# A mixture of 32 experts on one core: second layers one expert behind, the first matrix as one DMA in 64 KB runs

## The diff under test

The order on TensorE becomes first layer of expert x + 1, then second layer of expert x, throughout; one buffer is enough for the turned activation. A first matrix is dealt to the partitions eight rows at a time (64 KB per partition). It is loaded by one DMA, issued when the whole slot is free, and waited for as a whole; only the experts 0, 1 and 3 have it in halves and 2 and 31 in quarters. Up to expert 9 the queue issues the second matrix of expert e and then the first of e + 3; after that the second of e and then the first of e + 2. The last second matrix goes in quarters to the ring slot of the first matrix of expert 30. The parts of u are stored with the columns grouped as the gather reads them, so the gather's operand has no stride, and the operations that write the parts write with a stride.

```diff
-W1_LOADS, W1_ROWS = 2, 4
+W1_ROWS = KC
+CAUGHT_UP = 9
...
-        u_parts = area("u_parts").bitcast(BF16).rearrange("p (s t d) -> p s t d", s=3, t=TT)
+        u_parts = area("u_parts").bitcast(BF16).rearrange("p (s t k q) -> p s t k q", s=3, t=TT, k=KC)
+        parts_by_column = u_parts.rearrange("p s t k q -> p s t q k")
...
-            def load_w1(x, slot, j):
-                rows = slice(j * W1_ROWS * P, (j + 1) * W1_ROWS * P)
-                sp.dma_start(w1[slot][:, j * W1_ROWS:(j + 1) * W1_ROWS, :],
-                             w_exp_in[0, x, rows, :].rearrange("(p b) n -> p b n", b=W1_ROWS)).then_inc(w1_in[slot][j], 16)
+            def load_w1(x, slot, piece, pieces, landed):
+                rows = slice(piece * KC // pieces, (piece + 1) * KC // pieces)
+                sp.dma_start(w1[slot][:, rows, :],
+                             w_exp_in[0, x].rearrange("(p b) n -> p b n", b=W1_ROWS)[:, rows, :]).then_inc(landed, 16)
...
             def reload_w1(i, x, slot):
-                sp.wait_ge(w1_used, 3 * i - 4)
-                load_w1(x, slot, 0)
                 sp.wait_ge(h_ready[1], i - 1)
-                load_w1(x, slot, 1)
+                load_w1(x, slot, 0, 1, w1_in[slot])
...
-                with sp.Fori(0, EXPERTS - 4, 2) as e:
-                    reload_w1(i0 + e + 3, e + 3, 1)
-                    reload_w2(i0 + e + 1, e + 1)
-                    reload_w1(i0 + e + 4, e + 4, 0)
-                    reload_w2(i0 + e + 2, e + 2)
-                reload_w1(i0 + EXPERTS - 1, EXPERTS - 1, 1)
-                for e in range(EXPERTS - 3, EXPERTS):
-                    reload_w2(i0 + e, e)
+                sp.wait_ge(w1_used, 3 * i0 + 5)
+                load_w1(3, 1, 0, 2, w1_fourth_in[0])
+                sp.wait_ge(h_ready[1], i0 + 2)
+                load_w1(3, 1, 1, 2, w1_fourth_in[1])
+                with sp.Fori(0, (CAUGHT_UP - 1) // 2) as pair:
+                    e = 2 * pair + 1
+                    reload_w2(i0 + e, e)
+                    reload_w1(i0 + e + 3, e + 3, 0)
+                    reload_w2(i0 + e + 1, e + 1)
+                    reload_w1(i0 + e + 4, e + 4, 1)
+                reload_w2(i0 + CAUGHT_UP, CAUGHT_UP)
+                with sp.Fori(0, (EXPERTS - 4 - CAUGHT_UP - 1) // 2) as pair:
+                    e = 2 * pair + CAUGHT_UP + 1
+                    reload_w2(i0 + e, e)
+                    reload_w1(i0 + e + 2, e + 2, 0)
+                    reload_w2(i0 + e + 1, e + 1)
+                    reload_w1(i0 + e + 3, e + 3, 1)
...
+                reload_w2(i0 + EXPERTS - 2, EXPERTS - 2)
+                sp.wait_ge(h_ready[1], i0 + EXPERTS - 1)
+                for q in range(4):
+                    load_last_w2(q)
...
-                            ins = mm(psum[:, XT, k * SLOTS:(k + 1) * SLOTS], u_parts[:, s, t, rows],
+                            ins = mm(psum[:, XT, k * SLOTS:(k + 1) * SLOTS], u_parts[:, s, t, k, :],
                                      sel[:, t, :], start=(n == 0), stop=(n == 5))
...
-                with pe.Fori(0, EXPERTS // 2 - 2) as pair:
-                    e = 2 * pair + 2
-                    x = e + 2
-                    first_layer(i0 + x, g0 + x, 0, w1_in[0], even0 + pair + 2, added=i0 + e - 1, turned=i0 + x - 1,
-                                gates_of=i0 + e)
-                    output_bias(i0 + e)
-                    second_layer(i0 + e, 0)
...
+                with pe.Fori(0, EXPERTS // 2 - 3) as pair:
+                    e = 2 * pair + 3
+                    i = i0 + e
+                    first_layer(i + 1, 0, w1_in[0:1], evens + pair + 1, added=i - 1, turned=i)
+                    output_bias(i)
+                    second_layer(i, w2, w2_in, seconds + e + 1)
...
+                first_layer(i, 1, w1_last_in, r + 1, added=i - 2, turned=i - 1, following=False)
+                output_bias(i - 1)
+                second_layer(i - 1, w2, w2_in, seconds + EXPERTS - 1)
+                turn_act(i)
...
+                second_layer(i, w2_last, w2_last_in, r + 1)
```

More of the change, by code:

```diff
@@ L283, in build, with by_row @@
         w2 = ring[:, 2 * SLOT_W1:].rearrange("p (k n) -> p k n", k=KC)
+        w2_last = ring[:, 0:SLOT_W2].rearrange("p (k n) -> p k n", k=KC)
+        def by_row(t):
+            return u[:, t, :].rearrange("p (q k) -> p q k", k=KC)
         def chunk_ap(name):
@@ L311, in build @@
             sem("topv_ready"), sem("gexp_ready"), sem("picked_ready"), sem("routed"))
-        w1_in = [[sem(f"w1_in{s}{j}") for j in range(W1_LOADS)] for s in range(2)]
+        w1_in = [sem(f"w1_in{s}") for s in range(2)]
+        w1_first_in = [[sem(f"w1_first_in{s}{j}") for j in range(2)] for s in range(2)]
         w1_third_in = [sem(f"w1_third_in{q}") for q in range(4)]
+        w1_fourth_in = [sem(f"w1_fourth_in{j}") for j in range(2)]
+        w1_last_in = [sem(f"w1_last_in{q}") for q in range(4)]
         w2_in = [sem(f"w2_in{j}") for j in range(W2_LOADS)]
+        w2_last_in = [sem(f"w2_last_in{q}") for q in range(4)]
         wout_half_used, w1_used, w2_used = sem("wout_half_used"), sem("w1_used"), sem("w2_used")
@@ L413, in _, with load_w1_quarter, load_last_w2 @@
                 load_chunk(name)
-            def load_w1(x, slot, j):
-                rows = slice(j * W1_ROWS * P, (j + 1) * W1_ROWS * P)
-                sp.dma_start(w1[slot][:, j * W1_ROWS:(j + 1) * W1_ROWS, :],
-                             w_exp_in[0, x, rows, :].rearrange("(p b) n -> p b n", b=W1_ROWS)).then_inc(w1_in[slot][j], 16)
-            def load_third_w1(q):
+            def load_w1(x, slot, piece, pieces, landed):
+                rows = slice(piece * KC // pieces, (piece + 1) * KC // pieces)
+                sp.dma_start(w1[slot][:, rows, :],
+                             w_exp_in[0, x].rearrange("(p b) n -> p b n", b=W1_ROWS)[:, rows, :]).then_inc(landed, 16)
+            def load_w1_quarter(x, slot, q, landed):
+                load_w1(x, slot, q, 4, landed[q])
+            def load_last_w2(q):
                 j, half = divmod(q, 2)
-                rows = slice(j * W1_ROWS * P, (j + 1) * W1_ROWS * P)
-                sp.dma_start(w1[0][:, 2 * q:2 * q + 2, :],
-                             w_exp_in[0, 2, rows, :].rearrange("(p b) n -> p b n", b=W1_ROWS)[:, 2 * half:2 * half + 2, :])                     .then_inc(w1_third_in[q], 16)
+                rows = slice(j * W2_ROWS * P, (j + 1) * W2_ROWS * P)
+                sp.dma_start(w2_last[:, 2 * q:2 * q + 2, :],
+                             w_exp_out[0, EXPERTS - 1, rows, :].rearrange("(p b) n -> p b n", b=W2_ROWS)[:, 2 * half:2 * half + 2, :]) \
+                    .then_inc(w2_last_in[q], 16)
             def load_w2(e, j):
@@ L448, in one_round @@
                     sp.wait_ge(psum_full, full("rv1"))
-                    load_w1(0, 0, 0)
+                    load_w1(0, 0, 0, 2, w1_first_in[0][0])
                     sp.wait_ge(psum_full, full("rg1"))
-                    load_w1(0, 0, 1)
+                    load_w1(0, 0, 1, 2, w1_first_in[0][1])
                     sp.wait_ge(psum_full, full("pv1"))
                     sp.wait_ge(freed["dve"], drained("rg1"))
-                    load_w1(1, 1, 0)
+                    load_w1(1, 1, 0, 2, w1_first_in[1][0])
                     sp.wait_ge(psum_full, full("rT1"))
                     sp.wait_ge(rows_ready, 2)
-                    load_w1(1, 1, 1)
+                    load_w1(1, 1, 1, 2, w1_first_in[1][1])
                     sp.wait_ge(wout_half_used, 1)
@@ L464, in one_round @@
                     for x in range(2):
-                        for j in range(W1_LOADS):
-                            load_w1(x, x, j)
+                        for j in range(2):
+                            load_w1(x, x, j, 2, w1_first_in[x][j])
                     for j in range(W2_LOADS):
@@ L473, in one_round @@
                         sp.wait_ge(h_ready[1], i0 + 1)
-                    load_third_w1(q)
-                with sp.Fori(0, EXPERTS - 4, 2) as e:
-                    reload_w1(i0 + e + 3, e + 3, 1)
-                    reload_w2(i0 + e + 1, e + 1)
-                    reload_w1(i0 + e + 4, e + 4, 0)
-                    reload_w2(i0 + e + 2, e + 2)
-                reload_w1(i0 + EXPERTS - 1, EXPERTS - 1, 1)
-                for e in range(EXPERTS - 3, EXPERTS):
-                    reload_w2(i0 + e, e)
+                    load_w1_quarter(2, 0, q, w1_third_in)
+                sp.wait_ge(w1_used, 3 * i0 + 5)
[14 more added lines that the diff above has]
+                    reload_w2(i0 + e + 1, e + 1)
+                    reload_w1(i0 + e + 3, e + 3, 1)
+                for e in (EXPERTS - 4, EXPERTS - 3):
+                    reload_w2(i0 + e, e)
+                    if e == EXPERTS - 4:
+                        reload_w1(i0 + e + 2, e + 2, 0)
+                for q in range(4):
+                    if q < 3:
+                        sp.wait_ge(w1_used, 3 * (i0 + EXPERTS - 3) + q + 1)
+                    else:
```

(141 more changed lines are left out.)

31 lines of the change are left out of this document (12 added, 19 removed).

## What the kernel has to compute

```python
def expert_block(args):
    tok_b, gate_b, e = args
    xb = x_pad[tok_b]                       # tokens of expert e
    h = xb @ w1[e] + b1[e]                  # w1[e]: 1024 x 2048, 8.39 MB
    y = clamped_swiglu(h) @ w2[e] + b2[e]   # w2[e]: 1024 x 1024, 4.19 MB
    return y * gate_b[:, None]
...
out = jnp.zeros((T + 1, D)).at[buf_tok].add(y_blocks.reshape(-1, D))
```

## The kernel as it stood

| what | value |
|---|---|
| device time, median of 3 runs | 1104.07 us |
| the profiled execution: device time, span | 1105.47 us, 1103.7 us |
| TensorE busy | 1024.8 us (93%) |
| granted TensorE clock, mean | 0.995 |
| HBM read | 426.36 MB, 387 GB/s over the span |
| first-layer matmuls (L802) | 479.6 us busy, 53.3 us idle before them, 50.7 of it for the first matrices' DMA |
| second-layer matmuls (L866) | 226.0 us busy, 1.1 us idle before them |
| gather matmuls (L780), 48 per expert | 58.9 us busy |
| one expert on TensorE where nothing is late (first layers at 284.56 and 311.16) | 26.60 us |
| 600 to 980 us: DMA busy share, rate | 1.00, 431 GB/s |

### One profiled run, no edit

The page is one execution under the profiler, slowest core; times in us unless marked ns, Lnnn a source line. Parts: engine busy times, 40 slices in busy tenths (PEclk is TensorE's granted clock), DMA queues, the critical chain, the costliest instruction groups (busy, mean ns, idle before and its releaser), DMA issues.

```text
span 1103.7 us, 14152 instructions
## 1 busy us (share of the span) xinstructions
PE 1024.8 (93%) x5908; PEld 398.2 (36%) x5908; DVE 279.4 (25%) x567; ACT 135.3 (12%) x262; POOL 15.2 (1%) x27
## 2 busy tenths in 40 slices
PE   8999998999999999999999999999999999999995
PEld 4445544333333333332333333333333333332331
DVE  2264343112222212222122212222222112222123
ACT  2134132000101000000000000000000000000011
POOL 0120000000000000000000000000000000000000
PEclk9999999999999999999999999999999999999998
DMA  9941696999899999999999999999999999999963
GB/s 340 363 120 72 284 418 273 401 432 434 331 431 425 435 432 424 436 426 429 431 432 431 431 439 424 435 433 424 435 433 424 435 432 425 435 426 431 430 254 156
DMA packets 31605, 427.74 MB, mean 388 GB/s; under 512 B 4960, under 2 KB 5408, under 8 KB 14848
## 3 DMA queue, kind: packets, MB, share of 16 engines
q1 hardware_dynamic: 30656, 425.12, 91.3%
q0 software_dynamic: 768, 2.25, 0.8%
q10 hardware_dynamic: 160, 0.07, 0.0%
HBM read 426.36 MB, written 1.05 MB: 387 GB/s over the span
## 4 chain that ended last, share of the span: by engine, by line
PE 53%; DMA 43%; DVE 1%; SPq 1%; issue 1%; ACT 0%; DVEq 0%
DMA ring<-in_w_exp_in 42%; PE psum L802 19%; PE psum L866 12%; PE psum L558 9%; PE psum L780 3%; PE psum L689 3%; PE psum L789 3%; PE psum L837 1%; PE psum L543 1%; DMA ring<-in_w_exp_out 1%; DMA acc<-in_x 1%; SPq L417 0%; SPq L428 0%; PE psum L845 0%; PE psum L853 0%
## 5 line engine op out<-in xcount | busy, mean ns | idle before, releaser
L802 PE MATMUL psum<-ring,state 128*64 128x512 f32 x2048 | 479.6, 601 | 53.3 <-DMA ring<-in_w_exp_in 50.7
L802 PEld LDWEIGHTS psum<-ring,state 128*64 128x64 f32 x2048 | 133.0, 136 | 327.7 <-issue 240.6
L866 PE MATMUL psum<-ring,state 128*64 128x512 f32 x1024 | 226.0, 593 | 1.1 <-DMA ring<-in_w_exp_out 1.1
L1405 DVE TENSOR_TENSOR acc<-acc,psum 128x1024 f32<-128x1024 f32 x64 | 78.1, 1221 | 483.4 <-PE psum L789 483.4
L935 ACT ACTIVATE state<-psum 128x512 f32<-128x512 f32 (+1 forms) x137 | 71.6, 546 | 850.7 <-PE psum L837 577.1
L866 PEld LDWEIGHTS psum<-ring,state 128*64 128x64 f32 x1024 | 73.2, 137 | 142.1 <-issue 137.1
L558 PE MATMUL psum<-ring 128*128 128x512 f32 x224 | 98.6, 598 | 0.0
L1410 DVE TENSOR_SCALAR state<-psum 128x512 f32<-128x512 f32 x32 | 22.1, 692 | 226.0 <-PE psum L802 226.0
L789 PE MATMUL psum<-state 64*128 64x512 f32 x256 | 72.8, 647 | 3.4 <-DVE acc L1405 2.0
L780 PEld LDWEIGHTS psum<-sel,state 128*128 128x128 bf16 x1584 | 55.4, 118 | 28.1 <-issue 28.1
L558 PEld LDWEIGHTS psum<-ring 128*128 128x128 f32 x224 | 42.6, 193 | 51.5 <-issue 51.4
(11 more groups left out here) (178 smaller groups left out, 301.9 us busy)
## 6 DMA issues: line engine op xcount, KB each, us to landing
ring<-in_w_exp_in SPq DMA_DIRECT2D x62, 4096.0 KB, 29.6
ring<-in_w_exp_out SPq DMA_DIRECT2D x64, 2048.0 KB, 19.0
ring<-in_w_in SPq DMA_DIRECT2D x6, 2048.0 KB, 15.3
ring<-in_w_exp_in SPq DMA_DIRECT2D x4, 2048.0 KB, 10.4
ring<-in_w_out SPq DMA_DIRECT2D x2, 2048.0 KB, 13.3
ring<-in_w_in SPq DMA_DIRECT2D x4, 512.0 KB, 8.1
acc<-in_x SPq DMA_DIRECT2D x2, 512.0 KB, 4.8
out<-ring SPq DMA_DIRECT2D x4, 256.0 KB, 2.7
```

Source lines behind the costliest of these rows:

```text
L802: ins = mm(psum[half * 64:half * 64 + 64, H0 + n, :], xT[:, k, :], w1[slot][:, k, cols], start=(k == 0), stop=(k == KC - 1))
L866: ins = mm(psum[half * 64:half * 64 + 64, Y, :], lhs, w2[:, k, half * NW:(half + 1) * NW], start=False, stop=(k == KC - 1))
L1405: v.tensor_tensor(acc[:, t, :], acc[:, t, :], psum[:, at:at + 2, :].rearrange("p b n -> p (b n)"), ALU.add).then_inc(comb_added, 1)
```

## A guess before measuring

DMA was taken to pace the loop: expert 30's first matrix at 1016.2 + 9.8 + 3.1 + 1.0 - 2.4 = 1027.7, TensorE's tail ending at 1092.6 against 1092.7 before; hence 1103.5 us, range 1097 to 1110.

## On the chip

The kernel now needs 2.2% more time.

The changed kernel takes 1128.99 us (median of 4 runs, 1126.49 to 1133.21) beside 1105.17 us for the kernel before (4 runs): ratio 1.0221, 95% interval 1.0183 to 1.026. It is slower by 23.8 us.

What follows compares the result with a forecast made beforehand.

Steps and rivals of the forecast that it cites:

- the sum: Expert 30's first matrix: 1016.2 + 9.8 + 3.1 + 1.0 - 2.4 = 1027.7; TensorE's remaining steps bring the end to 1092.6.
- the tail: After expert 30's first matrix at 1027.7, TensorE runs unhindered: 26.6, 17.6, 7.3, 3.7, 7.0 and 2.7, ending at 1092.6.
- the gains and losses cancel: Whole kernel: the changed end at 1092.6 us equals the earlier end at 1092.7, so no net change.
- the late issue: Fifth expert's first matrix waits for its whole slot, to 233.6 rather than 221.8: 3.1 us more DMA idle.
- DMA standing still: Early loop: 9 us idle before the fifth expert's first matrix, 3.1 more than the 5.9 before, plus 1 us later.
- the switch of load order: Where the queue's load order changes in the loop: 1 us of DMA idle added.
- The rate: Loop DMA: 64 KB runs save eight runs per engine and expert, 0.08 us x 29 = 2.4 us.
- that pace: Loop over experts: DMA-bound, first layers 29.21 us apart before, less 0.08 us per expert from longer runs.

## Afterwards

### Why the prediction was wrong

The prediction was 1103.5 us, no change; the kernel took 1128.99 us, 23.8 us more than before. The balance of the runs, each taken over the kernel before: storing u's parts as changed +21.0, the new order of experts, with the first matrices still in halves, -13.3, whole-slot loads and waits +16.1 (16.9 by the two medians directly), together +23.8.

The same by stages, from the two profiled executions, whose spans are 24.7 us apart: the load of the third expert's first matrix goes out 20.6 us later; from there to the landing of expert 30's first matrix it takes 5.9 us more, the second matrix that now stands ahead of it left out; the rest is 1.7 us shorter. The forecast had nothing for the first stage, 1.7 us more for the second and 1.8 less for the third.

- **The main cause was not in the sum at all.** The prediction costed the DMA and the order of experts and left out what writing the parts with a stride takes, though the diff names it. With only that layout put into the kernel before, it took 1125.18 us instead of 1104.13 (ratio 1.0191, 1.0172 to 1.0209). The six writes of the parts step 256 bytes from one 2-byte element to the next: ScalarE's went from 1.06 to 4.75 us each, VectorE's last one from 1.23 to 4.71, and the first gather started at 187.38 us instead of 169.40. DMA, which sets the pace of the loop behind it, stood still (busy share 0.00 from 180 to 190 us), as the ring was full, and in the kernel before nothing absorbed the delay. Writing the same layout contiguously, with the reads stepping 32 bytes, brought the changed kernel to 1114.19 us. The Trainium skill, on the page "SBUF — State Buffer", section "Door 1: The DMA port swizzle", says that SBUF has lines of 16 bytes and that each access to a new line pays, with up to 4 float32 or 8 bfloat16 of stride free. The runs agree that both steps cost, but not that the price is one: a step of 32 bytes on the read side doubled ScalarE's copy, a step of 256 bytes on the write side made it 4.5 times as long. For a stride of exactly 8 bfloat16 the measurement is against it: the 48 gather matmuls took 1.57 us contiguous, 1.79 with a stride of 4 and 3.08 with a stride of 8 elements.
- **What the layout costs depends on the gather it replaces.** In the kernel before, the gather's stride of 4 elements cost little (1.79 against 1.57 us), so the layout brought a loss of 21.0 us. With matrices dealt eight rows at a time the alternative is a stride of 8 (3.08 us), and the layout cost 12.3 us with halves (1112.11 against 1099.57, each over the kernel before) and 10.8 with whole-slot loads. In both pairs of profiled executions the kernel with the slower gather took 3.3 or 3.4 us longer from the load of the third expert's first matrix on, 1.5 of them in the tail. In the pair with halves another 2.8 us are its very first layer at a lower clock (9.87 us for 32 matmuls against 7.09). What is left of the difference is not resolved.
- **The step "the gains and losses cancel" was mis-sized, and hid two large terms.** Without the parts, the order and the loads together cost 2.8 us (23.8 against 21.0 over the kernel before), not -0.6. The new order is worth 13.3 us where the parts are stored as changed and the halves kept. Most of it is in the tail, where the last second matrix no longer waits for the one before it to be used up. One DMA for the whole slot gives 16.1 back: with halves issued and awaited singly the changed kernel took 1112.11 us; with halves awaited singly but issued together 1117.86. The prediction counted the late issue, but it compared the two tails only as they came out, and never asked what TensorE loses by not starting on the first half (11.1 us, of which 8.1 behind the landing of expert 30's first matrix).
- **DMA standing still.** The prediction foresaw 9 us idle before the load of the fifth expert's first matrix. With the parts in column order, where the first gather starts as early as before, DMA was busy 0.25 of the 10 us at 230 to 240, so idle for 7.5 us: near it, though that kernel's gather takes 1.5 us more per expert than the forecast assumed. With the parts written contiguously it was busy 0.54 of the same 10 us. In the changed kernel itself the gaps are spread over four windows and sum to 6.9 us against 5.9 before: 1.0 us more where 4.1 were forecast, the switch of load order (2.05 us at 485 to 490) included.
- **The rate was right.** The long runs were to save 0.08 us per expert (29 times that is 2.3 us, not the 2.4 of the sum). Where TensorE waits for the second half of every second matrix, these waits end 29.14 us apart with 64 KB runs (359.79 to 388.93, parts in column order) and 29.21 us apart with 32 KB runs in the same order of experts (337.23 to 366.44, the changed kernel with halves): 0.07 us.
- **But the loop did not keep that pace.** From the load of the third expert's first matrix (196.34 us) to the landing of expert 30's (1052.47) the changed kernel took 15.7 us more than before, of which 9.8 are the second matrix now ahead of it: 5.9 us where 1.7 were forecast. Its first layers start 29.41 us apart (611.32 to 1052.47, 15 experts). Waits of 2.4 to 3.9 us for a whole matrix are often followed by a low granted clock (last section); the second layer then ends late, and so does the issue of the next load. With the same whole-slot loads but the slower gather filling TensorE's slack the waits were 0.9 to 1.8 us, the clock full, and the spacing 29.19 us (627.03 to 1035.63, 14 experts). With the fast gather kept and the parts written contiguously the low clock was there again, and the spacing 29.38 us (539.45 to 1009.52, 16 experts). With halves issued together but awaited singly the clock was full and the spacing 29.22 us (601.34 to 1010.41, 14 experts). The low clock and the slower pace thus come and go together; that the one makes the other is argued, as each of these runs changed the waits too.
- **The tail came out as forecast.** From expert 30's first matrix to the end of the last combine 64.9 us were forecast and 64.6 measured. That the matrix came at 1052.5 instead of 1027.7 us is the start and the loop.

One thing stays open: the changed kernel with the parts alone put back in column order took 1117.12 us, 8 us above what was expected of it. Its profiled execution lies 9.4 us of span above that of the kernel before: 1.9 until the load of the third expert's first matrix, 7.7 in the loop and -0.2 behind it, the second matrix that changed its place left out. It is also the fastest of its four, 2.2 us below their median, and no profile shows where that part goes.

### What to carry to other kernels

A layout that makes a repeated read contiguous moves the stride to its writer: cost the writer by its own rows, and ask whether it stands on the one path on which the bottleneck (here DMA) is waiting with nothing queued. If the permutation must be made, try the write contiguous and the read stepping: here that took 14.8 us off the kernel. A merged load saves its few runs (0.07 us per expert here) but doubles what must be free before it is issued and landed before work starts: look at both ends, and at the last load of the stream above all, where the half that could have been computed early is paid in full.

### What the runs showed of the hardware

- Strided access, 128x1024 elements per operation, float32 in and bfloat16 out, as the traces have it:

| operation | contiguous | reads step 32 bytes | writes step 256 bytes |
|---|---|---|---|
| ScalarE copy | 1.06 us | 2.05 us | 4.75 us |
| VectorE copy | 0.69 us | 1.09 us | 2.45 us |
| VectorE subtraction (last) | 1.23 us | 1.99 us | 4.71 us |
| GpSimd subtraction | 2.13 us | 2.64 us | 4.77 us |

The subtractions of the last column also read one bfloat16 operand in steps of 256 bytes. VectorE's other subtraction, which only reads so and writes contiguous float32, took 1.93 us instead of 1.22.

- The granted clock. Windows of the changed kernel over the start of three first layers, the first after a wait of 1.17 us, the others after 3.40 and 2.63 us (the column before DMA share is the granted clock):

```profile
640.50:645.80 5.30, 5.29 (x24) 1.64 (x24) 0.00 (x0) 0.00 (x0) 0.00 (x0) 1.00 0.97 408
905.20:913.50 8.30, 8.29 (x26) 2.59 (x26) 0.00 (x0) 0.00 (x0) 0.00 (x0) 0.64 1.12 478
1023.30:1030.30 7.00, 6.97 (x24) 2.44 (x24) 0.00 (x0) 0.00 (x0) 0.00 (x0) 0.76 1.00 428
```

After the short wait the clock is at its 2.4 GHz level throughout; after the longer ones 0.64 and 0.76 of it on average, so part of the stretch was at 1.2 GHz, and 24 matmuls took 8.32 and 7.07 us instead of 5.37. After other waits as long (3.51 us before the first layer at 523.61, 3.14 before that at 670.26, 2.83 before that at 816.92) they took 5.37, so a wait does not always bring it: of the 11 waits of 2.4 to 3.9 us, 8 did. Where first layers were awaited by halves, with waits of at most 1.5 us, every one in the loop ran at the full clock. The very first one varied as well: 7.09 us for 32 matmuls before and in the changed kernel with halves (after an idle of 11.2 us), 9.93 with halves issued together after the same idle, 8.76 in the changed kernel, 9.33 with column order after an idle of only 1.95 us.
